# Selector in rounded parts, weights in runs, logits ahead of their stage, and the last norm inside the experts' stage

### What does this kernel compute?

```python
# branch C: mLSTM, per block of tokens
dmat = jnp.where(causal, b[..., :, None] - b[..., None, :] + ig[..., None, :], -jnp.inf)
m_t = jnp.maximum(inter, jnp.max(dmat, axis=-1))
wqk = jnp.exp(dmat - m_t[..., None]) * jnp.einsum('bhtd,bhsd->bhts', q, k)
num = s_inter[..., None] * jnp.einsum('bhtd,bhde->bhte', q, c) + jnp.einsum('bhts,bhse->bhte', wqk, v)
den = s_inter * jnp.einsum('bhtd,bhd->bht', q, n) + jnp.sum(wqk, axis=-1)
h = num / jnp.maximum(jnp.abs(den), jnp.exp(-m_t))[..., None]
...
mixed = g[:, :, 0] * (ya @ w_pa) + g[:, :, 1] * (yb @ w_pb) + g[:, :, 2] * (yc @ w_pc)
x = _layer_norm(DN_ALPHA * x + mixed @ w_out, ln1_g, ln1_b)
f = _moe(x, router_w, router_b, exp_w1, exp_b1, exp_w2, exp_b2)       # top 4 of 32 experts
ple = jax.nn.sigmoid(x @ ple_gate_w + ple_gate_b) * (p[i] @ ple_w)
x = _layer_norm(DN_ALPHA * x + f + ple, ln2_g, ln2_b)
```

### What does the change do?

- mLSTM: the matmuls that bring the mask and the row `w` into the scores' bank become float32r. `w` is split into three rounded parts on 96 partitions during the sample attention stage ahead, on ScalarE and VectorE, with selector and masks prepared there as well. `divide` has one instruction fewer.
- `stage_out`: the 13 pieces of `w_out` that follow the first three come in four transfers, ten of them into a buffer of the route stage, instead of one by one into a ring of three. Two thirds of the router's logits are multiplied ahead of the last tile's transposes.
- `stage_route`: the last third of the logits, then four of nine p tiles are turned, then the logits; the other p tiles are turned among the units. The loads and casts follow that order.
- The last norm runs at the end of the experts' block: its vectors are loaded into the second weight buffer during the last slot block, its tiles into the first weight buffer once the last scatter has landed, and its square-root table is loaded by an operation of its own ahead of it.

```diff
+                if s == 7:
+                    act.wait_ge(parts_zeroed, 2)
+                    nc.scalar.copy(m.w_parts[0:H], m.w[:]).then_inc(parts_high, 1)
+                if s == 9:
+                    act.wait_ge(parts_left, 1)
+                    nc.scalar.copy(m.w_parts[32:32 + H], m.w[:])
+                if s == 11:
+                    nc.scalar.copy(rest[:], m.w[:]).then_inc(parts_high, 1)
+                if s == 13:
+                    for n, tile in enumerate((g.ident, g.causal, g.causal_s)):
+                        nc.scalar.copy(m.masks[:, n, :], tile[:])
...
+                if s == 8:
+                    dve.wait_ge(parts_high, 1)
+                    nc.vector.tensor_tensor(m.w[:], m.w[:], m.w_parts[0:H].bitcast(F32), ALU.subtract
+                                            ).then_inc(parts_left, 1)
+                if s == 12:
+                    dve.wait_ge(parts_high, 2)
+                    dve.wait_ge(parts_left, 1)
+                    nc.vector.tensor_tensor(m.w_parts[64:64 + H], m.w[:], rest[:].bitcast(F32), ALU.subtract)
...
-                mask = g.causal_s if i == NT - 1 else g.causal
                 if i:
 
                     pe.wait_ge(dexp_ready, i)
-                nc.tensor.matmul(g.bank[0][:], g.ident[:], mask[:].unsqueeze(1).broadcast_to([P, H, P]), start=True,
+                nc.tensor.matmul(g.bank[0][:], m.masks[:, 0, :],
+                                 m.masks[:, 2 if i == NT - 1 else 1, :].unsqueeze(1).broadcast_to([P, H, P]), start=True,
                                  stop=False, skip_group_check=True)
                 for h in range(H):
-                    last = nc.tensor.matmul(g.bank[0][:, h * P:(h + 1) * P], g.sel[:, h, :], m.w[:, cols],
+                    last = nc.tensor.matmul(g.bank[0][:, h * P:(h + 1) * P], m.sel_parts[:, h, :], m.w_parts[:, cols],
                                             start=False, stop=(h == H - 1), skip_group_check=True)
...
-                link(nc.vector.tensor_scalar(den[:, 0], num[:, :, HD], -1.0, None, ALU.mult))
-                link(nc.vector.tensor_tensor(den[:, 1], den[:, 0], num[:, :, HD], ALU.max))
+                link(nc.vector.scalar_tensor_tensor(out=den[:, 1], in0=num[:, :, HD], scalar=-1.0, in1=num[:, :, HD],
+                                                    op0=ALU.mult, op1=ALU.max))
...
+def router_logits(nc, g, rw, x1T, c):
+
+    lo, hi = CHUNKS3[c]
+    for k in range(DT):
+        last = nc.tensor.matmul(g.bank[2 + c][0:NE, 0:CHUNK3], rw[:, k, :], x1T[:, k, lo:hi], start=(k == 0),
+                                stop=(k == DT - 1))
+    return last
...
+        RUNS = ((WR, 2), (WR + 2, DT - WR - 2), (DT, PIECES - DT + WR), (WR + PIECES, len(pieces) - WR - PIECES))
+        run_in = [sem(f"o_run_in{a}") for a in range(len(RUNS))]
+
+        def raw_pieces(n, count):
+
+            if WR <= n < WR + PIECES:
+                return route.wr[:, n - WR:n - WR + count, :]
+            return w[:, n % (WR + PIECES):n % (WR + PIECES) + count, :]
...
-            for n in range(WR, len(pieces)):
-
-                sp.wait_ge(w_split, n - WR + 1)
-                early.load(sp, n)
+            for (first, count), landed in zip(RUNS, run_in):
+                half, k = pieces[first]
+                if first + count == len(pieces):
+                    sp.wait_ge(w_split, WR)
+                sp.dma_start(raw_pieces(first, count), early.source[:, k:k + count, half * 512:(half + 1) * 512]
+                             ).then_inc(landed, 16)
             for i in range(NT):
...
-                    load_ahead(sp)
+                    sp.wait_ge(w_split, WR + PIECES)
+                    route.load_ahead(sp)
...
+                if i == NT + 1:
+                    pe.wait_ge(route.rw_in, 32)
+                    pe.wait_ge(moved, 12)
+                    pe.wait_ge(sum_ready, 2 * NT - 2)
+                    for c in range(2):
+                        router_logits(nc, g, route.rw, x1T, c)
                 if i >= 2:
                     turn(i - 2)
...
+            for i in range(3, 7):
+                sp.wait_ge(p_turned, (i - 3) // 2 + 1)
+                early.load_p(sp, i)
             for n in range(PIECES, 2 * PIECES):
                 sp.wait_ge(w_split, n - PIECES + 1)
                 early.load_piece(sp, n)
-            for i in range(3, NT):
+            for i in range(7, NT):
...
-            for c, (lo, hi) in enumerate(CHUNKS3):
-                for k in range(DT):
-                    last = nc.tensor.matmul(g.bank[3 + c][0:NE, 0:CHUNK3], rw[:, k, :], x1T[:, k, lo:hi],
-                                            start=(k == 0), stop=(k == DT - 1))
-                last.then_inc(logit_sum, 1)
-            for i in range(NT):
-                pe.wait_ge(p_in[i % 3], 16 * (i // 3 + 1))
-                if i >= 4:
-                    pe.wait_ge(p_moved, i // 2 - 1)
-                for k in range(2):
-                    last = nc.tensor.transpose(g.bank[6 + i // 2 % 2][:, (k * 2 + i % 2) * P:(k * 2 + i % 2 + 1) * P],
-                                               p_tok[:, i % 3, k * P:(k + 1) * P], g.ident[:])
-                if i % 2 or i == NT - 1:
-                    last.then_inc(p_turned, 1)
-                if i == 3:
-
-                    pe.wait_ge(logit_moved, 3)
-                    for j in range(NT):
-                        last = nc.tensor.transpose(g.bank[0][:, j * NE:(j + 1) * NE], lgT[:, j * P:(j + 1) * P],
-                                                   g.ident[0:NE, 0:NE])
-                    last.then_inc(logit_prod, 1)
-                    pe.wait_ge(b1_in, 32)
-                    for j in range(2):
-                        last = nc.tensor.transpose(g.bank[1][:, j * P:(j + 1) * P], b1_rows[:, j, :], g.ident[:])
-                    last.then_inc(b1_turned, 1)
+            router_logits(nc, g, rw, x1T, 2).then_inc(logit_sum, 1)
+            def turn_p(c):
+                if c == 2:
+                    pe.wait_ge(p_moved, 1)
+                if c == 3:
+                    pe.wait_ge(rank_read, 1)
+                for i in range(2 * c, min(2 * c + 2, NT)):
+                    pe.wait_ge(p_in[i % 3], 16 * (i // 3 + 1))
+                    for k in range(2):
+                        col = (k * 2 + i % 2) * P
+                        last = nc.tensor.transpose(g.bank[P_BANK[c]][:, col:col + P],
+                                                   p_tok[:, i % 3, k * P:(k + 1) * P], g.ident[:])
+                last.then_inc(p_turned, 1)
+
+            turn_p(0)
+            turn_p(1)
+            pe.wait_ge(logit_moved, 3)
+            for j in range(NT):
+                last = nc.tensor.transpose(g.bank[0][:, j * NE:(j + 1) * NE], lgT[:, j * P:(j + 1) * P],
+                                           g.ident[0:NE, 0:NE])
+            last.then_inc(logit_prod, 1)
+            pe.wait_ge(b1_in, 32)
+            for j in range(2):
+                last = nc.tensor.transpose(g.bank[1][:, j * P:(j + 1) * P], b1_rows[:, j, :], g.ident[:])
+            last.then_inc(b1_turned, 1)
             for n, (i, half) in enumerate(units):
...
+                if n == 0:
+                    turn_p(2)
+                if n in (3, 4):
+                    turn_p(n)
...
+            rows_high(0)
+            for n in range(PIECES // 2):
+                weight_high(n)
+            for c, (lo, hi) in enumerate(CHUNKS3):
+                if c == 2:
+                    act.wait_ge(logit_sum, 1)
+                nc.scalar.copy(lgT[:, lo:hi], g.bank[2 + c][0:NE, 0:CHUNK3]).then_inc(logit_moved, 1)
+            p_high_part(0)
+            for n in range(PIECES // 2, PIECES):
+                weight_high(n)
+            p_high_part(1)
+            rows_high(1)
...
+        last_norm = LastNorm(nc, ctx, sem, g, w2[:, 0:2, :])
...
+                if not ahead:
+                    sp.wait_ge(w2_split, 4 * n + 4)
+                    last_norm.load_norm(sp)
 
             each_block(sp, step)
+            last_norm.sync(sp)
...
+            last_norm.gpsimd(pool)
...
+            last_norm.scalar(act)
...
+            last_norm.vector(dve)
+
+
+class LastNorm:
...
+        self.nc, self.g, self.norm = nc, g, norm
+        self.res = g.rows[:].rearrange("p (i d) -> p i d", i=NT)
...
+    def load_norm(self, sp):
+        for a, v in enumerate((self.g.ln2_g, self.g.ln2_b)):
+            sp.dma_start(self.norm[:, a, :], v.broadcast_to([P, D])).then_inc(self.norm_in, 16)
+
+    def sync(self, sp):
+        sp.wait_ge(self.all_out, 1)
+        for i in range(NT):
+            sp.dma_start(self.res[:, i, :], self.g.residual_d[i * P:(i + 1) * P, :]).then_inc(self.res_in[i], 16)
+        yp = self.g.o_y_p[0].rearrange("(i p) d -> i p d", p=P)
+        for i in range(NT):
+            sp.wait_ge(self.y_ready, i + 1)
+            dst = yp[i] if i < NT - 1 else self.g.o_y_s.rearrange("b t d -> (b t) d")
+            sp.dma_start(dst, self.res[:, i, :]).then_inc(self.y_out, 16)
```

(168 more changed lines are left out.)

14 lines of the change are left out of this document (10 added, 4 removed).

### Where does the old version spend its time?

How to read it: one execution, slowest core, us unless ns; L and a number is a source line. 1 busy time by engine, 2 the same in 40 slices (tenths; PEclk the granted TensorE clock), 3 DMA queues, 4 the chain that set the end, 5 groups by cost and what they waited for, 6 DMA issues and landing times. The chain is left out here.

```text
span 2677.6 us, 40379 instructions
## 1 busy us (share of the span) xinstructions
PE 2475.0 (92%) x14989; PEld 2220.9 (83%) x14989; DVE 1596.6 (60%) x2522; ACT 1312.1 (49%) x2091; POOL 660.6 (25%) x491
## 2 busy tenths in 40 slices
PE   7999999998888899999989889799999999999990
PEld 6988797896657899999987567788898989989980
DVE  3666421207648555445534466688888888887774
ACT  4666320116435534334322223477777777776662
POOL 1000100004201011010113205144444544444433
PEclk8999999999989999999999999899999999999995
DMA  8321232203486565565534312699998989988854
GB/s 249 87 66 42 83 114 89 83 16 126 141 282 159 133 162 137 123 161 142 138 97 156 135 59 73 214 291 284 294 291 279 290 265 297 281 270 275 272 167 169
DMA packets 389435, 468.10 MB, mean 175 GB/s; under 512 B 17470, under 2 KB 312602, under 8 KB 389311
## 3 DMA queue, kind: packets, MB, share of 16 engines
q1 hardware_dynamic: 367213, 395.82, 47.5%
q0 software_dynamic: 17760, 60.34, 8.9%
q10 hardware_dynamic: 4338, 10.23, 1.0%
HBM read 397.63 MB, written 68.71 MB: 174 GB/s over the span
## 5 line engine op out<-in xcount | busy, mean ns | idle before, releaser
L3426 PE MATMUL banks<-slot_rowsT,expert_w_high 128*128 128x288 f32 (+2 forms) x2048 | 556.5, 353 | 4.9 <-DVE expert_w_low L3563 4.2
L3429 PE MATMUL banks<-slot_rowsT,expert_w_low 128*128 128x144 f32 (+2 forms) x2048 | 491.7, 240 | 0.0
L3429 PEld LDWEIGHTS banks<-slot_rowsT,expert_w_low 128*128 128x128 f32 x2048 | 396.1, 193 | 1.4
L3426 PEld LDWEIGHTS banks<-slot_rowsT,expert_w_high 128*128 128x128 f32 x2048 | 390.7, 191 | 7.0 <-DVE expert_w_low L3563 4.4
L3480 ACT CAST expert_w_high<-xT_then_expert_w 128x2048 fp32r<-128x2048 f32 x127 | 235.7, 1904 | 2.0 <-DMA xT_then_expert_w<-in_exp_w 2.0
L3563 DVE TENSOR_TENSOR expert_w_low<-xT_then_expert_w,expert_w_high 128x2048 fp32r<-128x2048 f32 x95 | 214.4, 2284 | 16.0 <-ACT expert_w_high L3480 16.0
L3348 POOL TENSOR_TENSOR expert_w_low<-xT_then_expert_w,expert_w_high 128x2048 fp32r<-128x2048 f32 x32 | 146.7, 4584 | 208.8 <-ACT expert_w_high L3480 208.8
L2214 PE MATMUL banks<-xT_chunk_high,w_gates_high 128*128 128x384 f32 x576 | 193.1, 335 | 4.5 <-DVE xT_chunk_low L2286 4.5
L2215 PE MATMUL banks<-xT_chunk_low,w_gates_high 128*128 128x384 f32 x576 | 193.0, 335 | 0.0
L2216 PE MATMUL banks<-xT_chunk_high,w_gates_low 128*128 128x384 f32 x576 | 192.9, 335 | 0.0
L3604 DVE TENSOR_TENSOR expert_w_low<-expert_w,expert_w_high 128x1024 fp32r<-128x1024 f32 x128 | 159.1, 1243 | 52.0 <-ACT expert_w_high L3508 52.0
(11 more groups left out here) (541 smaller groups left out, 6192.3 us busy)
## 6 DMA issues: line engine op xcount, KB each, us to landing
xT_then_expert_w<-in_exp_w SPq DMA_DIRECT2D x126, 1024.0 KB, 7.9
expert_w<-in_exp_w SPq DMA_DIRECT2D x32, 2048.0 KB, 9.6
w_gates<-in_w_in SPq DMA_DIRECT2D x72, 512.0 KB, 4.4
cached_k<-in_cache_sb_k SPq DMA_DIRECT2D x16, 1024.0 KB, 10.4
cached_v<-in_cache_sb_v SPq DMA_DIRECT2D x16, 1024.0 KB, 11.5
w_stream<-in_w_in SPq DMA_DIRECT2D x48, 256.0 KB, 4.5
w_proj<-in_w_pa SPq DMA_DIRECT2D x24, 512.0 KB, 5.2
w_stream<-in_w_in SPq DMA_DIRECT2D x16, 512.0 KB, 5.1
```

The costliest lines, as they stand in the source:

```text
L3426: nc.tensor.matmul(out[:, 0:2 * SLOTS].rearrange("p (a s) -> p a s", a=2)[:, :, 0:width], hi, xgT[:, par, k, :, 0:width], start=(place == ...
L3429: last = nc.tensor.matmul(out[:, 0:width], lo, xgT[:, par, k, 0, 0:width], start=False, stop=(place == DT - 1), skip_group_check=True)
```

### How long did it take before?

| what | value |
|---|---|
| median of 3 runs | 2684.75 us (2673.96 to 2687.96) |
| the profiled execution: time, span | 2679.33 us, 2677.6 us |
| PE (TensorE matmul) busy | 2475.0 us, 92% |
| PEld (TensorE weight load) busy | 2220.9 us, 83% |
| DVE (VectorE) busy | 1596.6 us, 60% |
| ACT (ScalarE) busy | 1312.1 us, 49% |
| POOL (GpSimd) busy | 660.6 us, 25% |
| granted TensorE clock, mean | 0.967 |

### Faster or slower?

New time over old: 0.9888, so faster.

The changed kernel takes 2649.21 us in the median of three runs (2648.88 to 2657.0), against 2684.75 us. The ratio is 0.9888 with a 95% interval of 0.9855 to 0.9922, that is 21 to 39 us less. The prediction was 2655 us, in a range of 2643 to 2670 us.

The account below looks back on a forecast made before the run. The prediction took each stage to be bound by its own limiting engine, VectorE in the mLSTM loop, so savings add: 3 + 6 + 4 + 5 + 13 = 31 us, less 1 for the split, giving 2655 us, range 2643 to 2670 us.

Parts of the forecast that it names:

- 4 + 5 us: Output and route stages: 4 us from filling TensorE's idle time with logits, 5 us from turning four p tiles instead of nine.
- 1 us of cost: Stage before the mLSTM: the split of `w` falls into slack, at most 1 or 2 us; the sum takes off 1.
- the terms of the mLSTM and the weights: mLSTM loop, paced by VectorE: 3 us; output stage, half of ScalarE's 12.5 us wait for later weight pieces: 6 us.
- that of the end: Behind the last scatter: VectorE starts the norm near 2624 instead of 2637.09 us, 13 us sooner; the norm keeps its pace.
- strongest way to the other side: Attention and route stages stall by 30 us from split and rearranged loads, earlier gains fall into later waits: 2690 us.
- without the block's end: End of the experts' block: taken as gone, so VectorE needs only the scatter's landing and one tile; part of 13 us.

### Why was the prediction right, and what in its sum was not?

The main cause of the 30 us (ratio 0.9888, 21 to 39 us) is that four stretches, each of which one part of the change touches, became shorter by 31 us together, and that the time of whole executions shows no later stage taking much of it back. Each stretch is measured from a fixed event to a fixed event, with the part present and with it put back. The events, first in the kernel before and then in the changed one; the last two numbers ahead of the semicolon are the first and the last start:

```profile
L1841 PE MATMUL banks<-causal,ident x16: 592/594/1190, 789.7 to 835.3; 128*128 128x512 f32 x16
L2214 PE MATMUL banks<-xT_chunk_high,w_gates_high x576: 334/334/657, 885.0 to 1381.0; 128*128 128x384 f32 x192
L2430 PE MATMUL banks<-w_out_high,mixT_high x144: 389/389/793, 1391.7 to 1506.0; 128*128 128x512 f32 x144
L3426 PE MATMUL banks<-slot_rowsT,expert_w_high x2048: 294/350/609, 1702.7 to 2602.7; 128*128 128x288 f32 x70, 128*128 128x320 f32 x70, 128*128 128x384 f32 x47
L3452 PE MATMUL banks<-expert_w_high,expert_act_parts x256: 390/393/404, 1735.0 to 2612.9; 128*128 128x512 f32 x128
```

```profile
L1872 PE MATMUL banks<-ident_and_masks x9: 475/480/481, 788.6 to 835.3; 128*128 128x512 f32 x9
L2246 PE MATMUL banks<-xT_chunk_high,w_gates_high x576: 333/334/658, 879.5 to 1376.6; 128*128 128x384 f32 x192
L2483 PE MATMUL banks<-w_out_high,mixT_high x144: 387/389/767, 1387.0 to 1492.4; 128*128 128x512 f32 x144
L3523 PE MATMUL banks<-slot_rowsT,expert_w_high x2048: 294/350/610, 1679.7 to 2587.6; 128*128 128x288 f32 x70, 128*128 128x320 f32 x70, 128*128 128x384 f32 x47
L3549 PE MATMUL banks<-expert_w_high,expert_act_parts x256: 390/393/405, 1713.9 to 2597.8; 128*128 128x512 f32 x128
```

| stretch | before, two executions | part alone put back | changed | predicted gain | gain |
|---|---|---|---|---|---|
| first mLSTM matmul to the next stage's first | 95.3, 97.2 us | 95.6 us | 90.9 us | 3 us | 4.4 to 6.3 us |
| first to last high matmul of the output stage | 114.3, 113.9 us | 114.7 us | 105.4 us | 6 us | 8.5 to 9.3 us |
| that last matmul to the experts' first | 196.7, 196.0 us | 198.1 us | 187.3 us | 4 + 5 us | 8.7 to 10.8 us |
| last matmul of all to the end | 64.7, 64.8 us | 64.6 us | 57.5 us | 13 us | 7.1 to 7.3 us |

The gains come to about 31 us in the changed kernel's trace, by the middles of the last column (5.4 + 8.9 + 9.8 + 7.2), the forecast 31 us before its 1 us of cost. The forecast was right in sign and size, and right that parts in successive stages add. That its sum came out so close is luck: the terms of the mLSTM and the weights were too small by 2.4 and 2.9 us, that of the end was nearly twice too large, by 5.8 us, and the errors cancelled. With the mLSTM part, the weights' part, the logits' part or the norm's part alone put back, the kernel took 21, 24, 18 and 17 us less than the kernel before; each with its own stretch's gain added, that is 24 to 33 us for the whole, so the 31 us are borne out to within some 7 us and no closer.

What the prediction named as the strongest way to the other side, a stall of the attention and route stages, did not come: the mLSTM's first matmul behind the attention came at 788.6 us, against 789.7 and 785.8 us in two executions of the kernel before, and the stretch with the route stage became shorter. Its price, 30 us, was called what the end wins, while the sum has 13 us for the end.

**mLSTM: the pace was misread.** The prediction put VectorE in charge of the loop, since it waited for the products only 2.1 us, and expected 3 us. With plain float32 put back, a tile takes 5.72 us on both engines and TensorE shows no idle row within it; with rounded parts it takes 5.37 us, and now TensorE waits for VectorE, 3.9 us in five waits. TensorE had paced the loop, and VectorE, nearly as full, took over at 0.35 us less, of which the instruction left out of each tile is about 0.2 us by its rows (the two were not put back apart). From VectorE's first to its last product in the loop it is 47.6 us with plain float32 and 43.8 us with rounded parts, 3.8 of the 4.7 us between these two kernels. A short wait of VectorE did not show that it was the limit. The mask's matmuls took 0.96 us from start to start in plain float32 and 0.32 us rounded, a third. (The Trainium skill, page "FP8 and Floating Point Precision", section "TensorE Precision Notes", says that true FP32 takes four passes through the array. The rows here show the time against rounded parts, a factor of three, and no run counts passes.)

The forecast's cost of splitting `w` in the sample attention stage, 1 us, does not show in that start time; the scatter of 4 us between two executions of the kernel before would hide it.

**Output weights: more than half of the wait went.** The prediction halved ScalarE's 12.5 us, on the ground that the transfers themselves remain. The wait fell to 4.2 us, and the stage became about 9 us shorter; with the pieces loaded one by one again it was 114.7 instead of 105.4 us and ScalarE waited 12.8 us. The four transfers still carry the same bytes, but none of the first three of them waits for a buffer any more, and the casts of landed pieces, 0.62 us each, run while the next ones come.

**Logits and p tiles: the size held, for slightly different reasons.** The 4.4 us of idle time were filled. Turning p tiles later was counted as a gain of 5 us, but five of the nine tiles still have to be turned among the units. The stretch up to the first unit became 10 to 11 us shorter (38.8 and 37.1 us before, 27.4 us now), and 1 to 2 us of it went in the units behind it (157.9 and 158.9 us to the experts' first matmul, 159.9 us now).

**The end: the step that failed is "without the block's end".** VectorE did start the norm 11.5 us sooner after the last scatter, near the 13 us of the forecast. But the end of the experts' block, which the prediction took as gone, was moved behind the norm. In the kernel before GpSimd spent 6.6 us there on a drain (an instruction that stands at the end of each engine's part of a block), and 2.4 us on that of the last block; in the changed kernel it spends 9.0 us on one drain from 2644.7 us, and the program waits 3.8 us for it after all stores are done. With one drain put right behind the last scatter, where GpSimd idles 13 us, that early drain took the same 6.6 us, the last one 2.45 us, and the stretch fell from 57.5 to 54.0 us. So the norm's new place is worth 7 us, not 13, and of the 5.8 us that are missing 3.5 us lay in the drain alone. About 1.5 us more is that VectorE began 8.9 us after the last scatter's start, where the forecast had 7.3 us without a row for it; the rest, under 1 us, stays open.

**A loss that the change need not explain.** The first pair of traces shows the experts' stage 8 us longer after the change (910.2 and 918.1 us). A second profile of the unchanged kernel gave 921.7 us, so that stage scatters by more than this without the change; with the change, or with most of it, it took 916 to 926 us in six traces. A give-back of a few us is not excluded. Between the two traces of the unchanged kernel TensorE's waits for gathered rows make most of the difference (4.9 and 12.1 us); in the first pair they make only 1.9 us of the 7.9 us, and TensorE's longer busy time 4.3 us. Why the gathers land later in some executions was not tried.

### What carries over to other kernels?

Where a kernel is a row of stages that end together, look for gains of different stages to add, as they did here to within some 7 us, and read each as a stretch between two fixed events in its own stage; the total of one pair of profiles hid 8 us here. Two engines that are nearly full in one loop show hardly any waits for each other: compare the period with the sum of each engine's rows before naming the limit. When work moves into another block, look for what the old block's end still has to do, above all GpSimd's drain behind indirect transfers, and give it a place where that engine idles.

### What did the runs show of the hardware?

GpSimd's drain behind the experts' scatters took 6598 ns in the kernel before in both executions, 6598 ns with the norm in its own stage, and 6598 ns where it was put right behind the last scatter, whose landing GpSimd had already waited for. So it is not a wait for that transfer to land. With the early drain done, the last one took 2452 ns, about the time of the addition that had begun with it, 2.34 us. (The Trainium skill, page "VectorE: DVE Perf Modes", section "The DRAIN you can't avoid", gives about 12 ns for the drains on all five engines that stand in a kernel's preamble and postamble. The drains here stand inside the program, and at the last block's end SyncE's took 7 ns and GpSimd's 2.4 to 9.0 us.) Whether the number of scatters sets its length was not tried.
